# Two RMS norms of a decoder trunk: rows scaled before a TensorE transpose in place of a product with a diagonal

## The edit

VectorE writes each whole tile, scaled by its reciprocal norms, to `XN`; TensorE transposes eight pieces of it against the identity. The two loads of norm weights leave GpSimd's queue: the first is issued by SyncE after the four tiles of `x`, the second after the remaining constants, each with its own semaphore. VectorE's waits for identity and weights go: TensorE waits for the identity, and the outputs for the weights.

```diff
         def norm_act_out(act, ph, q):
             if q == 0:
-                act.wait_ge(gain_in, 32)
+                act.wait_ge(gain_in[ph // 2], 16)
...
-        def gain_pool(pool):
-            for i in range(2):
-                pool.dma_start(gmix[:, i, :], gains[i][0].rearrange("(p k) -> p k", p=P)).then_inc(gain_in, 16)
-
-        def rstd_diag(t):
-            return XN[:, t, 0:P]
+        def gain_load(eng, i):
+            eng.dma_start(gmix[:, i, :], gains[i][0].rearrange("(p k) -> p k", p=P)).then_inc(gain_in[i], 16)
 
         def norm_dve(dve, ph, t):
-            if ph == 0 and t == 0:
-                dve.wait_ge(ident_in, 16)
-                dve.wait_ge(gain_in, 32)
             dve.wait_ge(rstd_done, NT * ph + t + 1)
-            dve.tensor_scalar(rstd_diag(t), ident, rstd[:, t:t + 1], None, ALU.mult).then_inc(xn_done, 1)
+            dve.tensor_scalar(XN[:, t, :], X[:, t, :], rstd[:, t:t + 1], None, ALU.mult).then_inc(xn_done, 1)
 
         def norm_dve_out(dve, ph, q, ks):
             for k in ks:
                 at, bank, gain = norm_at(ph, q, k)
+                if q + k == 0:
+                    dve.wait_ge(gain_in[ph // 2], 16)
...
         def norm_pe(pe, ph):
             for t in range(NT):
                 q, half = t // 2, t % 2
+                if ph + t == 0:
+                    pe.wait_ge(ident_in, 16)
                 pe.wait_ge(xn_done, NT * (ph // 2) + t + 1)
                 for k in range(KT):
                     if ph == 0 and t == 2 and k % 2 == 0:
                         pe.wait_ge(tr_out_d, k + 2)
-                    mm = pe.matmul(norm_at(ph, q, k)[1][:, half * P:(half + 1) * P], X[:, t, k:D:KT], rstd_diag(t), start=True, stop=True)
+                    mm = pe.transpose(norm_at(ph, q, k)[1][:, half * P:(half + 1) * P], XN[:, t, k:D:KT], ident)
...
             for t in range(1, NT):
                 sp.dma_start(X[:, t, :], tokens[:, t, :]).then_inc(sg(f"x_in{t}"), 16)
+            gain_load(sp, 0)
...
                 if c == c_q:
                     sp.dma_start(CE[:, P:], const_even[:, P:]).then_inc(consts_in, 16)
+                    gain_load(sp, 1)
...
             pool.memset(mhalf[:, :], -0.5).then_inc(mhalf_set, 1)
-            gain_pool(pool)
             pool.wait_ge(mhalf_set, 1)
```

More of the change, by code:

```diff
@@ L226, in program @@
         w_landed = [sem(f"w_landed{s}") for s in range(RING)]
-        ident_in, consts_in, params_in, odd_in, gain_in, router_in, gcol_in = (sem(s) for s in (
-            "ident_in", "consts_in", "params_in", "odd_in", "gain_in", "router_in", "gcol_in"))
+        ident_in, consts_in, params_in, odd_in, router_in, gcol_in = (sem(s) for s in (
+            "ident_in", "consts_in", "params_in", "odd_in", "router_in", "gcol_in"))
+        gain_in = [sem(f"gain_in{i}") for i in range(2)]
         mhalf_set = sem("mhalf_set")
@@ L446, in attn_pe @@
             pe.wait_ge(consts_in, 16)
-            pe.wait_ge(ident_in, 16)
             pe.transpose(PB[2][:, 0:48], cwr[0:48, :], ident[0:48, 0:48]).then_inc(sg("d_cw"), 1)
```

## What the kernel has to compute

```python
def rms_norm(x, gain=None):
    xf = x.astype(jnp.float32)
    y = xf * lax.rsqrt(jnp.mean(jnp.square(xf), axis=-1, keepdims=True) + EPS)
    if gain is not None:
        y = y * gain.astype(jnp.float32)
    return y.astype(x.dtype)

def reference(...):
    for layer in range(DEPTH):
        if layer % 2 == 0:
            x = x + attn_delta_mixer(rms_norm(x, ln_mix_even[i]), pos, w_in_even[i], ...)
        else:
            x = x + retention_mixer(rms_norm(x, ln_mix_odd[i]), pos, w_in_odd[i], w_out_odd[i])
        x = x + hierarchical_moe(rms_norm(x, ln_ffn[layer]), ...)
    return x
```

## Baseline

| what | value |
|---|---|
| median of 3 runs | 1869.29 us (1869.04 to 1871.68) |
| profiled execution, its own time | 1863.59 us |
| its span | 1861.8 us |
| PE busy (weight loads apart) | 1779.9 us, 96% |
| DVE busy | 657.0 us, 35% |
| ACT busy | 445.0 us, 24% |
| POOL busy | 239.3 us, 13% |
| mean granted TensorE clock | 0.981 of full |

### Its profile

The page is one execution under the profiler, slowest core; times in us unless marked ns, Lnnn a source line. Parts: engine busy times, 40 slices in busy tenths (PEclk is TensorE's granted clock), DMA queues, the critical chain, the costliest instruction groups (busy, mean ns, idle before and its releaser), DMA issues. The chain is left out here.

```text
span 1861.8 us, 23173 instructions
## 1 busy us (share of the span) xinstructions
PE 1779.9 (96%) x9225; PEld 1131.5 (61%) x9225; DVE 657.0 (35%) x1141; ACT 445.0 (24%) x845; POOL 239.3 (13%) x154
## 2 busy tenths in 40 slices
PE   7999777999999999999999999999999999999998
PEld 7778776864545454544777877777854444545453
DVE  3666665343233332323413113130342323233333
ACT  4355535221111111111332132313321111111110
POOL 2521001100000000000243244234100000000000
PEclk9989898999999999999999999999999999999999
DMA  8310020279999999999122212122189999999996
GB/s 191 91 45 1 1 92 2 91 274 409 409 409 410 410 410 410 410 409 399 55 91 91 89 47 90 65 72 91 52 341 409 409 409 410 410 410 409 410 410 251
DMA packets 140953, 460.44 MB, mean 247 GB/s; under 512 B 5329, under 2 KB 31153, under 8 KB 139985
## 3 DMA queue, kind: packets, MB, share of 16 engines
q1 hardware_dynamic: 140080, 457.07, 63.2%
q0 software_dynamic: 800, 2.35, 1.0%
HBM read 457.30 MB, written 2.10 MB: 247 GB/s over the span
## 5 line engine op out<-in xcount | busy, mean ns | idle before, releaser
L1524 PE MATMUL bank<-ring,SCR 128*64 128x512 f32 x2048 | 448.3, 593 | 1.1 <-DVE SCR L1504 0.9
L153 PE MATMUL bank<-ring_r 128*128 128x512 f32 (+1 forms) x1152 | 355.2, 389 | 1.4 <-ACT SCR L507 1.4
L1524 PEld LDWEIGHTS bank<-ring,SCR 128*64 128x64 f32 x2048 | 152.7, 137 | 290.3 <-issue 284.9
L153 PEld LDWEIGHTS bank<-ring_r 128*128 128x128 f32 x1152 | 216.4, 190 | 47.4 <-issue 3.1
L1535 PE MATMUL bank<-ring,SCR 128*64 128x512 f32 x1024 | 226.8, 595 | 0.0
L1812 DVE TENSOR_TENSOR X<-X,bank 128x512 f32<-128x512 f32 x256 | 164.0, 681 | 99.7 <-PE bank L1542 99.3
L1962 POOL TENSOR_TENSOR ring_r<-ring,ring_r 128x1024 fp32r<-128x1024 f32 x60 | 145.0, 2449 | 253.0 <-ACT ring_r L1955 253.0
L1542 PE MATMUL bank<-SCR_r 128*128 128x512 f32 x512 | 153.4, 422 | 5.2 <-DVE SCR_r L1551 4.5
L1535 PEld LDWEIGHTS bank<-ring,SCR 128*64 128x64 f32 x1024 | 70.8, 137 | 132.1 <-issue 128.5
L1554 DVE SCALAR_TENSOR_TENSOR SCR<-SCR,bank 128x512 f32<-128x512 f32 x32 | 23.9, 748 | 359.4 <-PE bank L1524 359.4
L153 PE MATMUL bank<-ring_r,SCR_r 128*128 128x512 f32 x576 | 139.8, 401 | 10.2 <-DVE X L2167 10.2
(11 more groups left out here) (399 smaller groups left out, 1778.7 us busy)
## 6 DMA issues: line engine op xcount, KB each, us to landing
ring<-in_w_gate_dram SPq DMA_DIRECT2D x64, 2048.0 KB, 15.1
ring<-in_w_up_dram SPq DMA_DIRECT2D x64, 2048.0 KB, 18.4
ring<-in_w_down_dram SPq DMA_DIRECT2D x64, 2048.0 KB, 14.7
ring<-in_w_in_odd_dram SPq DMA_DIRECT2D x8, 2048.0 KB, 8.7
ring<-in_w_in_even_dram SPq DMA_DIRECT2D x16, 512.0 KB, 6.5
ring<-in_w_in_odd_dram SPq DMA_DIRECT2D x8, 1024.0 KB, 8.1
ring<-in_w_out_odd_dram SPq DMA_DIRECT2D x4, 2048.0 KB, 7.7
ring<-in_w_out_even_dram SPq DMA_DIRECT2D x2, 2048.0 KB, 10.4
```

Of the source, the lines that this page charges most:

```text
L153: mm = pe.matmul(out, lhs[a], rhs[b], start=(first and i == 0), stop=(last and i == 2))
L1524: mm = pe.matmul(bank[SLOTS * u:SLOTS * u + SLOTS, :], x_tile(k, u), w[u][:, k, :], start=(k == 0), stop=(k == KT - 1))
```

## Measured

The edit hardly moved the run time (-0.27%).

| what | before | after |
|---|---|---|
| median | 1869.14 us, 8 runs (1862.94 to 1871.68) | 1863.43 us, 8 runs (1858.88 to 1866.04) |
| ratio | | 0.9973, 95% interval 0.9960 to 0.9985 |
| profiled execution, its own time | 1863.59 us | 1863.96 us |
| its span | 1861.8 us | 1862.2 us |
| PE busy | 1779.9 us | 1769.9 us |

The kernel became 0.27% faster, 5.0 us by the ratio (5.7 by the medians). The two profiled executions are almost equal in length, because that of before was one of the shortest of its kernel. So the two traces are compared stage by stage, each stage counted from its own start.

A forecast was written before the change was run, and what follows sets the result against it. It took TensorE to bind at the odd norm before and VectorE after: 5.2 us less, 1.9 given back for clock, net 3.3. With 0.5 lost at the first norm, 1869.3 - 3.3 + 0.5 = 1866.5 us, range 1862 to 1871.

The forecast's parts named there:

- no change (0.54): Whole kernel: a time within 0.2% of before, chance 0.54.
- faster (0.35): Whole kernel: faster by over 0.2%, chance 0.35.
- the line of 0.2%: Whole kernel: the bound between within 0.2% (chance 0.54) and faster by over 0.2% (0.35); slower had 0.11.
- the gain at the odd norm: Odd layer's norm: the projection starts near 905.5 us rather than 910.7, 5.2 us less; net 3.3 after the clock.
- the loss elsewhere: First norm: 0.5 us lost, between 0 and 2.5, from a longer TensorE wait and gain load 0 ahead of the weights.
- VectorE's scaling: Both norms: scaling 1024 columns takes 1.2 us a tile in place of 0.29; VectorE is the odd norm's new limit.
- The count in that step: Both norms: 64 diagonal matmuls take 15.5 us, 0.24 us each; 64 transposes need about 7 us.
- The clock behind the odd norm: After the odd norm: TensorE idles between tiles, its clock falls to 0.50, and 1.9 us is given back.
- the wait for the query weights: Start: the query projection waits at 37.12 us for ScalarE's copy, so the first norm's 3.7 us fall into a wait.
- the forecast's strongest way to a slower kernel: Clock falls at both norms, 1.9 us each; odd norm only 1 us earlier; weights 1.5 us later: about 1872 us.

## Looking back

### Why the prediction was right, and where its terms were off

The forecast was 1866.5 us, within 1862 to 1871, and the kernel took 1863.43: in the range and on the expected side. Its chances put no change (0.54) above faster (0.35), and faster it was, by 0.27%; the interval, 0.15 to 0.40%, reaches down past the line of 0.2%. That 1866.5 us came so near is in part luck: the gain at the odd norm was put too small and the loss elsewhere too small as well, and the two errors take from each other.

**The main cause is the odd layer's norm.** The forecast said that TensorE binds there for 15.5 us, that transposes cost it under half of that, and that VectorE's scaling then sets the pace. That held. From the last experts' batch to the first projection the stage fell from 21.64 to 14.39 us; it is 14.1 to 14.5 us in all five executions traced with transposes there and 21.2 to 21.6 in the three with products. Changing this norm alone made the kernel 6.0 us faster (ratio 0.9968, 0.9956 to 0.9980). With the whole change in place but TensorE multiplying the scaled tile by the identity in place of transposing it, nothing was left (0.9998), and the norm took TensorE 15.5 us again.

The count in that step was wrong, without harm. The forecast took 64 transposes for the 64 records of the products and put them at 7 us. The norm has 32 products, each in two passes of 0.24 us, and so 32 transposes of about 0.13 us: some 4 us of TensorE. No term of the sum used it, since VectorE binds.

**The size of that gain was too small: 5.2 us forecast, 7.25 measured.** The term that was off is VectorE's scaling. It was put at 1.2 us a tile, taken over from subtractions of 1024 columns with two tensor operands (two in 2.36 us), and it took 0.75 us. Four scalings stand in the chain up to the first projection, so 0.45 us on each makes 1.8 of the 2.05 us that are missing. This is a step that failed: the cost of one kind of instruction stood in for another's. The Trainium skill, "VectorE: DVE Perf Modes", section "Mode 2×_2P — use both read ports for one tensor", says that a float32 operation with a single tensor source in SBUF can run at twice the rate that two sources allow; the trace agrees in direction, 0.75 us against 1.18 for the same 1024 columns, a factor of 1.6 and not of 2.

**The clock behind the odd norm was foreseen, and is not certain.** The forecast took back 1.9 us for half clock after TensorE's waits. In the changed kernel the retention began with two windows at 0.58 and 0.57 and reached a fixed point of the retention after 55.6 us in place of 54.3. Of five traced executions with transposes there, three show this (55.6 us each) and two began at full clock (54.0 us), behind equal waits of 1.68 us; the three with products took 54.1 to 54.3. So the fall costs 1.3 to 1.5 us where it comes, not 1.9. The Trainium skill, "TensorE: Matmul & The Clock Gate", section "Part 4: PE-mode transpose", says that transposes do not count toward TensorE being busy as products do. The three falls would fit that; but in the kernel before, the clock rose from 0.50 to 0.96 while TensorE ran nothing but transposes (325.3 to 331 us), and the measurement decides: they can bring the clock up.

**The first norm was forecast to lose 0.5 us; changed alone it cost 2.8** (ratio 1.0015, 1.0006 to 1.0024), and the traces show most of that loss further on. That the time gained would fall into the wait for the query weights was right: in the changed kernel the key-value projection started 5 us earlier, the query projection 0.6. That the clock would fall around this wait was given as possible, "0 to 2.5 us". It fell in all three executions traced with the wait left empty, and the query projection took 23.6 to 24.3 us in place of 22.0. With five unused products in the wait it took 22.0 us again, at full clock; the whole kernel was then 1.4 us faster by the medians, which lies within the spread. This cost is partly paid back, as the query projection started at 33.5 to 36.5 us in these three and at 37.1 and 35.9 with the old first norm. The query projection ended at 57.1 to 60.8 us against 59.1 and 57.9: up to there no loss of 2.8 us shows in the traces. The weights were not late, as the forecast's strongest way to a slower kernel had it: ScalarE began to split the query weights at 29.3 to 32.3 us in the six executions with the moved loads, and at 32.9 and 31.6 without.

**What the forecast missed altogether** is the delta rule, the part of the even layer between the query projection and about 325 us. It took 266.2 and 266.8 us in the two executions traced with the old first norm, and 268.6 to 269.9 us in all six with the new one, the two with filled waits and the one with identity products among them. The forecast put nothing for it. TensorE's busy time there was 224.6 and 225.9 us in the two, and 228.0 in the changed kernel, and at one place between them the granted clock is 0.50 after the change and 1.00 before it, behind the same wait of 3.02 us. None of its instructions was changed; why the clock falls at other points is not settled. Two executions against six are a few, and no run was made for it, so that the new first norm causes it is likely and not shown.

The parts agree with the whole within their intervals: 6.0 us gained at the odd norm and 2.8 lost at the first make 3.2, and the whole change gave 5.0 (2.8 to 7.5) and, measured again, 5.8 (3.9 to 7.7). The medians lie closer: 7.8 gained, 2.3 lost, and 5.7 and 5.5 for the whole.

### What to carry to other kernels

A float32 product with a diagonal, used to scale and transpose at once, cost TensorE four times a transpose here (0.48 against about 0.13 us for 128x128); where TensorE sets the pace and VectorE has room, scale there and transpose. Where TensorE waits for a load anyway, a shorter stage in front of the load only makes the wait longer, and the clock may fall behind it: look for the next load on the path before a stage is shortened, and take the change only where it pays. Cost an instruction by a row of its own kind: operands from one tensor and from two differ. Compare the count of records in a row with the count of instructions in the code before a cost is put on one of them. And where a difference is 0.3%, compare also the stages that were not changed, in several traces: here one of them moved by 2 to 3 us.

### What the runs showed of the hardware that was not expected

- A float32 product of 128x128 by 128x128 left two records of 0.24 us (32 products, 15.5 us), a float32 transpose of the same tile one: eight took 1.16 us in the odd norm, their weight loads 0.97 (0.12 us each), at a granted clock of 1.00. The unused 128x512 products left two records each as well, 10 for 5.
- In the changed kernel's first norm, eight such transposes took 1.95 us though the granted clock of their window reads 1.00, and the first two key-value products behind them took 0.79 us, later ones 0.41. So early in a trace the durations say more than the clock column.
- A wait of 4.67 to 4.78 us in the start ended at half clock. Behind one of 2.22 us (the changed kernel measured again) the query projection began at full clock, fell to 0.50 about 1.3 us later and took 23.6 us. One of 3.02 us in the delta rule ended at full clock before and at 0.50 after. The length of the wait alone does not tell.
- VectorE scaled 128x1024 float32 from SBUF to SBUF in 0.75 us (one of eight took 1.10, in the first norm), and 128x128 in 0.29.
